# The last chunk's rows by a choice matrix, the gathered rows added on VectorE, and the normed input made in the first chunk

## What was changed

Four things change. The last chunk's result rows are no longer stored and gathered; VectorE builds a matrix that has each token's weight at the row of the last chunk that belongs to it (`choice`, two parts added), TensorE turns it behind the second down piece of the last chunk, and multiplies it with the result rows in SBUF. The gathers from DRAM start after the store of the chunk before the last; rows of the last chunk are read there as zeros, which a wider clearing has put in DRAM. The weighted sum of the gathered rows is done by VectorE, into the normed input (`gather_sum`), in place of 16 products on TensorE with diagonal matrices. The scaling and shifting of the normed input (`first_norm_out`, and a scaling of its two rows) moves from behind the last chunk into VectorE's order in the first chunks.

```diff
-            pool.dma_start(result_dram[(E + 1) * FC:, :].rearrange("(p q) (h n) -> p (q h) n", p=P, n=512),
-                           zeros.unsqueeze(1).broadcast_to([P, 2 * (MAX_CHUNKS - E), 512])
+            pool.dma_start(result_dram[E * FC:, :].rearrange("(p q) (h n) -> p (q h) n", p=P, n=512),
+                           zeros.unsqueeze(1).broadcast_to([P, 2 * (MAX_CHUNKS - E + 1), 512])
                            ).then_inc(S["spare_cleared"], 16)
...
-            pool.wait_ge(S["rows_stored"], 16 * last + 48)
+            pool.wait_ge(S["rows_stored"], 16 * last + 32)
...
             store_rows(bass.ds(last * FC, FC), last + 1)
-            store_rows(bass.ds(last * FC + FC, FC), last + 2)
+            act.wait_ge(S["sel_up"], 1)
+            act.activation(choice_T, ps[:, 6, :], ACT.Copy).then_inc(S["sel_ready"], 1)
...
             for j in range(DN_PIECES):
                 down(split + j, j)
-
-
-            pe.wait_ge(S["x1_ready"], 1)
-            pe.wait_ge(S["pair_diag_ready"], 1)
+                if j == 1:
+                    pe.wait_ge(S["sel_made"], 1)
+                    for b in range(TB):
+                        ins = pe.transpose(ps[:, 6, b * P:(b + 1) * P], choice[:, b * P:(b + 1) * P], ident[:])
+                    ins.then_inc(S["sel_up"], 1)
+
             for b in range(TB):
-                if b == TB - 1:
-                    pe.wait_ge(S["y_out"], last + 2)
+                pe.wait_ge(S["acc_ready"], b + 1)
                 for half in range(2):
                     pe.matmul(ps[:, FIN_BANK[b] + half, :], ident[:], resid[:, b, half * 512:(half + 1) * 512],
                               start=True, stop=False)
-            for b in range(TB):
-                for k in range(2):
-                    pe.wait_ge(back_landed[2 * b + k], 16)
-                    for half in range(2):
-                        ins = pe.matmul(ps[:, FIN_BANK[b] + half, :], pair_diag[k][b],
-                                        back[k][b][:, half * 512:(half + 1) * 512], start=False, stop=(k == 1))
+                if b == 0:
+                    pe.wait_ge(S["y_out"], last + 2)
+                    pe.wait_ge(S["sel_ready"], 1)
+                for half in range(2):
+                    ins = pe.matmul(ps[:, FIN_BANK[b] + half, :], choice_T[:, b * P:(b + 1) * P],
+                                    rows_out[:, half * 512:(half + 1) * 512], start=False, stop=True)
                 ins.then_inc(S["sum_up"], 1)
...
+            step(dve.tensor_scalar(small[:, 40:41], upto[:, E - 1:E], -1.0, None, ALU.add))
+            step(dve.tensor_scalar(small[:, 24:24 + 2 * TB], chunk8, small[:, 40:41], None, ALU.is_equal))
+            step(dve.tensor_tensor(small[:, 24:24 + 2 * TB], small[:, 24:24 + 2 * TB], weights, ALU.mult))
+            dve.tensor_copy(small[:, 32:32 + 2 * TB], pos8)
...
+            def first_norm_out(b):
+
+                step(dve.tensor_tensor(resid[:, b, :], resid[:, b, :], ln_rows[0], ALU.mult))
+                step(dve.tensor_tensor(resid[:, b, :], resid[:, b, :], ln_rows[1], ALU.add))
+
             turned_low(S["xT_high"], 1, XH, S["xT_ready"])
             for j in range(2, GU_PIECES):
                 low(None, j)
+                if j == 3:
+                    dve.wait_ge(S["lnrow_landed"], 48)
+                    dve.wait_ge(S["lnrow0_landed"], 16)
+                    dve.wait_ge(S["u2_made"], TB)
+                    step(dve.tensor_scalar(RV[:, 0:2 * D], RV[:, 0:2 * D], ALPHA, None, ALU.mult))
+                if j in (4, 7):
+                    first_norm_out((4, 7).index(j))
             for j in range(2):
                 low(0, j)
+            first_norm_out(2)
             hidden(1)
             turned_low(S["xT_high"], 2, XH, S["xT_ready"])
...
                 for j in range(4, CHUNK_PIECES):
                     low(i, j)
+                    if split and j == 7:
+                        first_norm_out(3)
                 hidden(i + 2)
...
             turned_low(S["hT_high"], last + 1, HH, S["hT_ready"])
 
-            dve.wait_ge(S["lnrow_landed"], 48)
-            dve.wait_ge(S["lnrow0_landed"], 16)
-            step(dve.tensor_scalar(RV[:, 0:2 * D], RV[:, 0:2 * D], ALPHA, None, ALU.mult))
             for b in range(TB):
-                step(dve.tensor_tensor(resid[:, b, :], resid[:, b, :], ln_rows[0], ALU.mult))
-                ins = dve.tensor_tensor(resid[:, b, :], resid[:, b, :], ln_rows[1], ALU.add)
-            ins.then_inc(S["x1_ready"], 1)
-            for k in range(2):
-                for b in range(TB):
+                for k in range(2):
+                    n, dst = k * TB + b, (choice, choice_2)[k][:, b * P:(b + 1) * P]
+                    step(dve.tensor_scalar(dst, iota_r, small[:, 32 + n:33 + n], small[:, 24 + n:25 + n],
+                                           ALU.is_equal, ALU.mult))
+            dve.tensor_tensor(choice, choice, choice_2, ALU.add).then_inc(S["sel_made"], 1)
+
+            def gather_sum(b):
+
+                for k in range(2):
                     n = k * TB + b
-                    ins = dve.tensor_scalar(pair_diag[k][b], ident[:], small[:, 16 + n:17 + n], None, ALU.mult)
-            ins.then_inc(S["pair_diag_ready"], 1)
+                    dve.wait_ge(back_landed[2 * b + k], 16)
+                    ins = dve.scalar_tensor_tensor(out=resid[:, b, :], in0=back[k][b], scalar=small[:, 16 + n:17 + n],
+                                                   in1=resid[:, b, :], op0=ALU.mult, op1=ALU.add)
+                    if k == 0:
+                        step(ins)
+                ins.then_inc(S["acc_ready"], 1)
+
+            gather_sum(0)
+            gather_sum(1)
             result(CHUNK_PIECES * last + CHUNK_PIECES, 16 * last + 32)
-
+            gather_sum(2)
...
             measure(0)
+            gather_sum(3)
             for b in range(1, TB):
                 affine(b - 1)
                 measure(b)
```

More of the change, by code:

```diff
@@ L228, in build @@
         rows_in, h_tok, rows_out = (RA[:, n * D:(n + 1) * D] for n in range(3))
-        pair_diag = [[RA[:, 3 * D + (k * TB + b) * P:3 * D + (k * TB + b + 1) * P] for b in range(TB)]
-                     for k in range(2)]
         silu, gf_row = (RQ[:, n * D:(n + 1) * D] for n in range(2))
@@ L259, in build @@
         rout = RV[:, 0:512]
+        choice, choice_2, choice_T = RG[:, 0:512], RG[:, 1024:1536], RG[:, 512:1024]
         ident = sb("ident", [P, P])
@@ L326, in build @@
             nT_up u2T_ready logits_up rcopy_ready rank_up idx_up
-            rconst routed_hot tables_ready idx_now rexp slots_ready prob_e
+            rconst routed_hot tables_ready idx_now sel_made sel_up sel_ready acc_ready rexp slots_ready
             gathered rows_up xT_high xT_ready silu_done h_ready h_up hT_high hT_ready y_out rows_stored
-            front_split_h front_freed first_half_used uT_high uT_split_done rows_turned rows_copied mod_stored few_ready x1_ready pair_diag_ready sum_up
-            ga_landed u2row_landed gf_landed wout_split wout_free raw_freed split_h split_l piece_used u2_made
+            front_split_h front_freed first_half_used uT_high uT_split_done rows_turned rows_copied mod_stored few_ready sum_up
+            ga_landed u2row_landed gf_landed wout_split split_h split_l piece_used u2_made
             sp_exp row_set spare_cleared uT_ready_d gather_go u2T_ready_d fin_ask fin_got out_stored dve_step act_step pool_step""".split():
```

## The computation

```python
x = layer_norm(ALPHA * x + (1 + g_a) * mixer(u), ln1_g, ln1_b)      # the "normed input"
u = x * (1 + sc_f) + sh_f
# each token: two experts of its best group, weights gate_w; an expert is (silu(x @ w_gate) * (x @ w_up)) @ w_down
y = segment_sum(yb[dest] * sorted_w[:, None], sorted_tok)            # 512 x 1024
x = layer_norm(ALPHA * x + (1 + g_f) * y, ln2_g, ln2_b)
```

## Where the time went without the edit

| what | value |
|---|---|
| time, median of 3 runs (lowest to highest) | 1056.48 us (1054.57 to 1057.1) |
| the profiled execution: its time, its span | 1055.22 us, 1053.5 us |
| TensorE (PE) busy | 967.3 us, 92% |
| VectorE (DVE) busy | 836.3 us, 79% |
| ScalarE (ACT) busy | 579.3 us, 55% |
| GpSimd (POOL) busy | 141.2 us, 13% |
| HBM read, written | 290.08 MB, 25.72 MB |
| one steady chunk, TensorE | about 34.5 us |

### One profiled run, no edit

One profiled execution on the slowest core, in us unless ns is written; L12 is line 12 of the kernel. 1 busy time (PEld: TensorE's weight loads), 2 busy tenths in 40 slices (PEclk: granted clock), 3 DMA queues, 4 the chain that ended last, 5 costly groups with the idle time before them and its releaser, 6 DMA issues.

```text
span 1053.5 us, 12971 instructions
## 1 busy us (share of the span) xinstructions
PE 967.3 (92%) x4520; PEld 783.2 (74%) x4520; DVE 836.3 (79%) x742; ACT 579.3 (55%) x480; POOL 141.2 (13%) x168
## 2 busy tenths in 40 slices
PE   3598999999999973899999999999999999999875
PEld 2466888877777862788888888888888888888752
DVE  4689743558885558789989999999998999899866
ACT  0422222157774140676777777777777777777700
POOL 2310220022222441000000000000000000000012
PEclk9699999999999975999999999999999999999988
DMA  9898953275527244899999999999999999999625
GB/s 344 337 364 311 379 182 88 84 250 158 155 77 249 85 138 179 332 357 369 390 411 391 376 385 401 389 386 378 402 389 393 390 398 394 392 382 390 253 84 196
DMA packets 91260, 316.20 MB, mean 300 GB/s; under 512 B 7392, under 2 KB 7488, under 8 KB 91232
## 3 DMA queue, kind: packets, MB, share of 16 engines
q1 hardware_dynamic: 80144, 280.54, 71.1%
q0 software_dynamic: 7392, 25.80, 7.0%
q10 hardware_dynamic: 3696, 9.48, 2.3%
HBM read 290.08 MB, written 25.72 MB: 300 GB/s over the span
## 4 chain that ended last, share of the span: by engine, by line
PE 80%; DVE 11%; DMA 4%; issue 2%; ACT 2%; POOL 1%; SPq 1%; DVEq 0%; POOLq 0%; ACTq 0%
PE ps L973 67%; PE ps L1251 3%; DVE RG_f L1343 2%; DMA RAW_f<-in_w_mod_dram 2%; PE ps L1110 1%; PE ps L1067 1%; PE ps L1199 1%; PE ps L987 1%; PE ps L957 1%; PE ps L1097 1%; DVE SPLIT_f32r L1353 1%; DMA RAW_f<-in_w_in_dram 1%; PE ps L1077 1%; PE ps L1055 1%; PE ps L1044 1%
## 5 line engine op out<-in xcount | busy, mean ns | idle before, releaser
L973 PE MATMUL ps<-SPLIT_f32r,RE_f32r 128*128 128x512 f32 x2576 | 613.4, 392 | 8.2 <-DVE RE_f32r L1738 8.2
L973 PEld LDWEIGHTS ps<-SPLIT_f32r,RE_f32r 128*128 128x128 f32 x2576 | 484.2, 189 | 108.7 <-issue 6.0
L1719 DVE TENSOR_TENSOR SPLIT_f32r<-RAW_f,SPLIT_f32r 128x2048 fp32r<-128x2048 f32 x204 | 464.2, 2289 | 50.7 <-ACT SPLIT_f32r L871 47.4
L871 ACT ACTIVATE SPLIT_f32r<-RAW_f 128x2048 fp32r<-128x2048 f32 x204 | 391.3, 1920 | 158.2 <-PE ps L973 157.5
L973 PE MATMUL ps<-RA_f32r,SPLIT_f32r 128*128 128x512 f32 x320 | 103.2, 401 | 7.7 <-DVE RQ_f32r L1418 4.0
L973 PEld LDWEIGHTS ps<-RA_f32r,SPLIT_f32r 128*128 128x128 f32 x320 | 61.8, 193 | 22.5 <-DVE SPLIT_f32r L1353 4.4
L639 POOL COPY row_now<-row_idx 128x1 int32 (+1 forms) x17 | 7.9, 467 | 481.0 <-PE ps L1251 481.0
L698 ACT ACTIVATE SPLIT_f32r<-RAW_f 128x2048 fp32r<-128x2048 f32 x14 | 26.6, 1909 | 83.3 <-DMA RAW_f<-in_w_in_dram 53.1
L973 PE MATMUL ps<-RE_f32r,SPLIT_f32r 128*128 128x512 f32 x160 | 63.7, 398 | 0.0
L1343 DVE SCALAR_TENSOR_TENSOR RG_f<-RAW_f,cond,RG_f 128x1024 f32<-128x1024 f32 x42 | 53.9, 1284 | 5.4 <-DMA RAW_f<-in_w_mod_dram 3.0
L1353 DVE TENSOR_TENSOR SPLIT_f32r<-RAW_f,SPLIT_f32r 128x2048 fp32r<-128x2048 f32 x12 | 27.5, 2290 | 27.8 <-ACT SPLIT_f32r L698 26.8
(11 more groups left out here) (244 smaller groups left out, 871.5 us busy)
## 6 DMA issues: line engine op xcount, KB each, us to landing
RAW_f<-in_w_gate_dram SPq DMA_DIRECT2D x68, 1024.0 KB, 7.0
RAW_f<-in_w_up_dram SPq DMA_DIRECT2D x68, 1024.0 KB, 7.5
RAW_f<-in_w_down_dram SPq DMA_DIRECT2D x68, 1024.0 KB, 7.1
RAW_f<-in_w_mod_dram SPq DMA_DIRECT2D x24, 1024.0 KB, 9.7
RAW_f<-in_w_in_dram SPq DMA_DIRECT2D x14, 1024.0 KB, 7.9
RQ_f32r<-qk_rows SPq DMA_DIRECT2D x40, 256.0 KB, 4.1
expert_rows<-RA_f ACTq DMA_DIRECT2D x18, 512.0 KB, 6.8
qk_rows<-RQ_f32r POOLq DMA_DIRECT2D x32, 256.0 KB, 5.4
```

Of the source, the lines that this page charges most:

```text
L871: act.activation(split_piece(n0 % SPLIT_SLOTS, 0), raw_piece(n0 % RAW_SLOTS), ACT.Copy).then_inc(S["split_h"], 1)
L973: ins = pe.matmul(out, lhs[a], rhs[b], start=first and n == 0, stop=last and n == 2)
L1719: dve.tensor_tensor(split_piece(n0 % SPLIT_SLOTS, 1), raw_piece(n0 % RAW_SLOTS), as_f32(split_piece(n0 % SPLIT_SLOTS, 0)), ALU.subtract).t ...
```

## Measured

Change in run time: +0.15%.

| what | before | after |
|---|---|---|
| time, median of 20 runs each | 1055.32 us | 1057.06 us |
| span of the profiled execution | 1053.5 us | 1054.8 us |
| tail: start of the last down product to the end of the last VectorE operation | 46.36 us | 38.96 us |
| first chunks: start of the first gate/up product to the end of the second chunk's | 51.66 us | 61.01 us |
| start of the first gate/up product | 416.78 us | 416.15 us |

The ratio of after to before is 1.0015, with a 95% interval of 1.0009 to 1.0021: slower by 0.15%, and outside the predicted range. The spans add up: -7.40 in the tail, +9.35 in the first chunks, -0.63 for the earlier start, together +1.3 us.

The account below looks back on a forecast made before the run. The prediction took TensorE to bound the expert stage, with a serial tail at the end: 7.2 us gained there less 3.6 us lost in the first chunks, from 1056.48 us, gave 1052.7 us, range 1049.5 to 1056.

Parts of the forecast that it names:

- The tail: After the last down product: gathers wait only for the chunk before, VectorE is free 9.0 us earlier, 7.2 us gained.
- The inserted work: First chunks: three blocks and the scaling before the first hidden product; 3.1 us remain, a longer pause may cost 0.5 more.
- the fourth block: First chunks: the last block of the normed input's moved operations is absorbed, with no cost in the sum.
- the move's price of 3.6 us: First chunks: moving the normed input's nine operations there costs 3.6 us, which saturated TensorE never gives back.
- this part cannot be given back: First chunks: TensorE is saturated afterwards, so nothing gives back the time lost there.
- strongest way to the other side: First chunks: 12 us of inserted work absorbed nowhere, holding back split pieces, against 7.2 gained: 1061 us; chance of slower 0.07.
- Its sum: Whole kernel: 7.2 - 3.6 = 3.6 us gained; with 1056.48 before, 1052.7 us.

## Looking back

### Why the prediction was wrong: one wait in the first chunk that it did not price

**The cause, outright.** The new tail saves 7.4 us, and the first chunks lose 9.35 us. Of the loss, about 5 us come from VectorE's 6.82 us wait for the first norm row, and that row is late because of four small VectorE operations of 0.73 us in all, which the change put ahead of the first weight piece's split (VectorE's subtraction that makes a piece's low part). With the load issued earlier and nothing else changed the kernel took 1052.35 us (0.9962 of before); with the four operations moved behind two split pieces, 1052.55 us (0.9969 of before); the changed kernel took 1057.06 us (1.0015 of before). In the traces the first chunks took 51.66 us before and 61.01 us in the changed kernel, and 55.76 and 55.43 us in these two runs: 5.3 to 5.6 us of the loss are the late row's, and 3.8 to 4.1 us the inserted work's.

**The tail: right.** The prediction had the gathers start after the store of the chunk before the last, the first pair land 11.5 us after that chunk's eviction began, VectorE measure the first block 20.0 us after it, and 7.2 us gained. Measured: the addition of the second gathered row starts 11.5 us after it (1010.21 to 1021.70), measuring 20.0 us after it, and the tail is 7.40 us shorter. The changed kernel without the normed input's work took 1048.32 us against 1056.23.

**The inserted work: right in kind and nearly in size.** The prediction had three blocks and the scaling cost 3.1 us on TensorE's path and up to 0.5 us for the clock, and the fourth block nothing. The move alone, on the kernel before, cost 2.6 us (1058.78 against 1056.23); its first chunks were 4.1 us longer (55.76 against 51.66), in an execution that reached them 1.2 us sooner. In the changed kernel with the load early the work cost 4.0 us (1052.35 against 1048.32). The main part of this cost is named correctly: two operations of 1.22 us ahead of the hidden product. Put behind it, they gave back 2.8 us (1049.53 us). The fourth block was absorbed: from the end of the first chunks to the last down product every kernel took 535.5 us.

**The step that failed: the move's price of 3.6 us, which was 9.35 us.** The term that it lacks is the wait for the first norm row. The prediction took VectorE's idle time ahead of the split pieces for the scaling, and did not ask whether the row to be scaled had landed by then. The kernel before shows how near that was. GpSimd's timeline of before (start us, us):

```profile
414.57 0.18 POOL L639 COPY row_now<-row_idx 128x1 int32<-128x1 int32 x1 [5.33 <-PE ps L1251]
416.53 0.99 POOL L624 DMA_INDIRECT RA_f<-u_rows,row_now  x1 [1.78 <-issue]
417.53 0.60 POOL L653 DMA_DIRECT2D RV_f<-in_ln_g_dram  x1
```

Issued at 417.53 and landing 5.1 us later, the row is there at 422.6, and VectorE's next split started at 423.49: less than a microsecond to spare, with a scaling of 1.23 us to be fitted in. The same engine in the changed kernel:

```profile
413.94 0.56 POOL L639 COPY row_now<-row_idx 128x1 int32<-128x1 int32 x1 [5.31 <-PE ps L1252]
416.27 2.88 POOL L624 DMA_INDIRECT RA_f<-u_rows,row_now  x1 [1.78 <-issue]
419.16 0.60 POOL L653 DMA_DIRECT2D RV_f<-in_ln_g_dram  x1
```

and VectorE there, beside it:

```profile
409.97 4.47 DVE L1721 TENSOR_TENSOR SPLIT_f32r<-RAW_f,SPLIT_f32r 128x2048 fp32r<-128x2048 f32 x2
414.87 1.22 DVE L1745 TENSOR_TENSOR RE_f32r<-ps,RE_f32r 128x1024 fp32r<-128x1024 f32 x1 [0.42 <-ACT RE_f32r L900]
416.01 4.48 DVE L1721 TENSOR_TENSOR SPLIT_f32r<-RAW_f,SPLIT_f32r 128x2048 fp32r<-128x2048 f32 x2
```

Read the six lines together. The first pair of splits ends at 414.44, and the copy, ready at 413.94, is done at 414.50. The gather's issue comes 1.78 us behind the copy, at 416.27, when the third split has been running since 416.01; that split ends at 418.29, and the issue ends 0.87 us after it, at 419.16. In the kernel before, the first pair ended at 414.05, the copy found VectorE idle at 414.57, and the gather's issue began at 416.53, while VectorE's L1738 (which reads one operand from PSUM) still ran and 0.11 us before the next split. It took 0.99 us. So the first pair ended 0.52 us ahead of the copy before, and 0.50 us behind the copy's start now: 1.0 us, of which 0.76 us are the four small operations and 0.26 us a copy that came earlier (the first gather's issue took 1.06 rather than 1.30 us). The copy's 0.38 us more put the gather's issue 0.26 us into the third split, and that was enough.

Then a second loss is added. In the kernel before, the load was ahead of the weight piece of 1 MB that SyncE issued at 419.10; in the changed kernel it came behind one issued at 418.46. In the three traces in which it came behind such a piece (the changed kernel, the same without the normed input's work, and the move with the four operations on the kernel before) it took 8.1, 8.2 and 8.3 us to land; ahead of it (before, the move alone, the four operations put behind) 5.1, 6.2 and 4.7, and in the two kernels with the earlier load 4.1 and 3.6. That the weight piece's traffic is what delays it fits the order in all eight traces, but was not tried by itself.

From 427.3 on VectorE is late with the pieces of the first chunk. TensorE waits 1.87 and 1.67 us for two of them, then 6.87 us for the hidden product and the turned rows, and its clock falls to 0.50 in that pause. It is saturated for the 15 chunks that follow (535.5 us before and after), so all of it reaches the end. The prediction did say that this part cannot be given back, and its strongest way to the other side had the inserted work hold back the split pieces. It sized that at 12 us for the work itself, of which nine operations make 11.0 us; what held the pieces back was a wait, and the work cost 4 us. Its sum has a slip as well: 1056.48 less 3.6 is 1052.9 and not 1052.7, which changes nothing here.

### What to carry to other kernels

When work is moved into an engine's idle time, price its inputs as well as its duration: note when each lands, by the trace, and how much room there is before the slot. Here the room was 0.9 us, behind a chain of GpSimd operations and a DMA that took 4.7 to 8.3 us. Put the load of such an input ahead of whatever its queue waits for (here the kernel was then 3.9 us faster than before, and not slower), and put moved work behind, not ahead of, the operation that the busiest engine waits for (2.8 us more).

### What the runs showed of the hardware

GpSimd's copies and gather issues, which read indices in SBUF, waited for a VectorE operation with both inputs in SBUF that had begun before them. The second gather's issue took 0.99 us where it began 0.11 us ahead of a split, beside an operation with one input in PSUM, and 2.88 us where it began 0.26 us into a split. The copy of 128 values took 0.18 us against an idle VectorE, and 0.54 to 0.76 us where the first pair of splits still ran; it ended 0.04 to 0.06 us behind the pair. In the tail of the changed kernel the gathers' issues took 0.94 us while VectorE was idle, and up to 1.97 us once it added rows from SBUF:

```profile
1018.84 0.94 POOL L665 DMA_INDIRECT RAW_f<-expert_rows,dest  x1 [0.30 <-issue]
...
1021.83 1.97 POOL L665 DMA_INDIRECT RAW_f<-expert_rows,dest  x1 [0.30 <-issue]
```

The Trainium skill's page "SBUF — State Buffer", section "Who interferes with whom", says that a VectorE instruction with two SBUF inputs contends with a GpSimd instruction that reads SBUF, and its section "SBUF: two separate sides" that the shared ports are locked for the whole instruction and the loser fully blocks. By that rule, the traces agree: 2.88 us is the 2.02 us to the split's end and 0.87 us of work. The same page of the Trainium skill reports of a probe in which such VectorE operations did not stall a DMA issued by GpSimd, and infers why. Here that holds for the plain load, which took 0.60 us while a split ran, and not for the indirect gather, where the measured 2.88 us decide.

In the changed kernel TensorE's granted clock was 1.00 from 420 us until its 6.87 us pause, 0.50 (1.2 GHz) from 448 to 456 us, 4 us into the work that followed, and 0.65 in the next 2 us. In the kernel before it was 0.56 and 0.59 in the 4 us behind the 2.72 us pause, and the second product and its transposes took 0.98 us less.
